# Twelve gate blocks a layer as three rounded-fp32 passes, with the residual rows kept in DRAM meanwhile

### What does this kernel compute?

```python
def mixer_block(x, ...):                     # x: 1 x 512 x 1024, fp32
    h = rmsnorm(x, attn_norm)
    proj = h @ w_in                          # columns: heads of A, latents of B, 2048 gate columns
    qa, ka, va, cq, ckv, kpe, glog = split(proj)
    ya = sliding_window_attention(...) @ w_oa    # 8 heads, window 128
    yb = causal_block_attention(...) @ w_ob      # 8 heads, full causal
    gates = sigmoid(glog + b_gate)
    ga, gb = gates[..., :1024], gates[..., 1024:]
    return (ga * ya + gb * yb) @ w_o

for l in range(2):
    x = x + mixer_block(x, ...)
    x = x + hier_moe(rmsnorm(x, ffn_norm[l]), ...)   # 32 experts, two per token
```

### Which lines change?

Twelve of the sixteen gate blocks of each layer, those in the attention, become three passes on rounded fp32 (F32R) parts: high by high, high by low, low by high. ScalarE makes the high part of a block's weights, GpSimd the low part. The low part of the activations moves to another place so that it survives; the high part is copied by ScalarE, during the projection, to where the residual rows X lie. X is stored to DRAM at the start of layer 2 (in layer 1 it is the input, already there) and loaded back in both layers when the gates are done. In the attention TensorE now issues scores, transposes and values of a step first, then all its gate steps.

```diff
+    x_dram = nc.dram_tensor("x_kept", (TT, P, D), F32).ap()
...
-        hT_lo = at("hT_lo", [P, KD, T], F32R, 80 * K)
+        hT_lo = at("hT_lo", [P, KD, T], F32R, 204 * K)
+        hT_kept = at("hT_hi_kept", [P, KD, T], F32R, 96 * K)
+        gw_hi = at("gate_w_hi", [P, 4, KD, P], F32R, 112 * K)
+        gw_lo = [None] + [at(f"gate_w_lo{c_}", [P, KD, 512], F32R, 16 * s_ * K) for c_, s_ in ((1, 0), (2, 3), (3, 2))]
...
# sync
+                    if l > 0:
+                        for tt in range(TT):
+                            sp.wait_ge(comb, TT * (l - 1) + tt + 1)
+                            sp.dma_start(x_dram[tt], X[:, tt, :]).then_inc(x_kept, 16)
...
+                    sp.wait_ge(gates_ps, JOBS)
+                    for tt in range(TT):
+                        sp.dma_start(X[:, tt, :], x_dram[tt] if l else x[0, tt * P:(tt + 1) * P, :]).then_inc(x_back, 16)
# scalar
+                        if i == TT and l > 0:
+                            act.wait_ge(x_kept, 16 * TT * l)
+                        if i >= TT:
+                            act.activation(hT_kept[:, i - TT, :], hT_hi[:, i - TT, :].bitcast(F32), ACT.Copy).then_inc(hT_cp, 1)
...
+                    def gate_hi(q):
+
+                        c, j = divmod(q, 4)
+                        if j == 0:
+                            act.wait_ge(w_in_dma[("g0", "g2", "g1", "g3")[c]], 16)
+                        act.wait_ge(gates_ps, max(MLA_JOBS, q - 3))
+                        act.activation(gw_hi[:, j, :, :], gate_raw(q), ACT.Copy).then_inc(gw_h, 1)
...
+                    act.wait_ge(bias_st, 16)
                     mla_rows(0)
...
                     mla_T(2)
+                    gate_hi(MLA_JOBS)
                     mla_T(3)
+                    gate_hi(MLA_JOBS + 1)
...
                             gate_tanh(done)
+                            if done + 2 < JOBS:
+                                gate_hi(done + 2)
# tensor
+                        if q >= MLA_JOBS:
+                            if k == 0:
+                                pe.wait_ge(hT_cp, KD)
+                                pe.wait_ge(gw_l, q - MLA_JOBS + 1)
+                            hi, lo = gw_hi[:, q % 4, k, :], gw_lo[q // 4][:, k, col:col + P]
+                            pe.matmul(b[:, :], hi, hT_kept[:, k, :], start=k == 0, stop=False)
+                            pe.matmul(b[:, :], hi, hT_lo[:, k, :], start=False, stop=False)
+                            ins = pe.matmul(b[:, :], lo, hT_kept[:, k, :], start=False, stop=k == KD - 1)
...
                     for s in range(STEPS):
-                        for part in range(3):
-                            if part == 0 and s < 16 and s % 2 == 0:
-                                scores_A(s)
...
-                            before = GATE_DONE[s - 1] if s else 0
-                            until = before + -(-(GATE_DONE[s] - before) * (part + 1) // 3)
-                            while done < until:
-                                gate_matmul(done)
-                                done += 1
+                        if s < 16 and s % 2 == 0:
+                            scores_A(s)
+                        if 16 <= s < NU:
+                            scores_B(s)
+                        if 0 <= s - 2 < NU:
+                            transposes(s - 2)
+                        if s % 2 and 0 <= s - 5 < NU:
+                            values(s - 5)
+                        while done < GATE_DONE[s]:
+                            gate_matmul(done)
+                            done += 1
# vector
+                        if i == 0:
+                            dve.wait_ge(x_back, 16 * TT)
                         dve.wait_ge(wo_ps, i + 1)
# gpsimd
+                    for q in range(MLA_JOBS, JOBS):
+                        pool.wait_ge(gw_h, q - MLA_JOBS + 1)
+                        col = q % 4 * P
+                        pool.tensor_tensor(gw_lo[q // 4][:, :, col:col + P], gate_raw(q), gw_hi[:, q % 4, :, :].bitcast(F32),
+                                           ALU.subtract).then_inc(gw_l, 1)
```

More of the change, by code:

```diff
@@ L248, in trunk @@
         rt = at("routing", [P, 512], F32, 186 * K)
-        pre_rel = at("rel_rows", [BUCKETS + 1, AH], F32, 204 * K)
-        pre_hot = at("hot_rows", [BUCKETS + 1, BIAS_W], F32, 205 * K)
-        pre_bias = at("bias_sb", [AH, BIAS_W], F32, 207 * K)
+        pre_rel = at("rel_rows", [BUCKETS + 1, AH], F32, 144 * K)
+        pre_hot = at("hot_rows", [BUCKETS + 1, BIAS_W], F32, 145 * K)
+        pre_bias = at("bias_sb", [AH, BIAS_W], F32, 147 * K)
         assert misc <= 204 * K and base + 221 * K <= nc.sbuf_usable_end, (misc, nc.sbuf_usable_end - base)
@@ L275, in trunk @@
                                         ("pre_dma", "pre_consts", "pre_bias", "pre_vec"))
-        cst_ld, bias_st, rows_ld, small_ld, out_st, moe_done, experts_done, entered, scattered = (
+        cst_ld, bias_st, rows_ld, small_ld, out_st, moe_done, experts_done, entered, scattered, x_kept = (
             ctx.enter_context(nc.semaphore(n)) for n in (
                 "consts_loaded", "bias_stored", "colrows_loaded", "small_loaded", "out_stored", "moe_done", "experts_done",
-                "layer_entered", "all_scattered"))
+                "layer_entered", "all_scattered", "x_kept"))
         c_ld = [ctx.enter_context(nc.semaphore(f"c{c_}_loaded")) for c_ in ("0a", "0b", "1", "2")]
@@ L299, in trunk @@
         late_ld = sem("late_loaded")
+        hT_cp, gw_h, gw_l, x_back = (sem(n) for n in ("hT_hi_copied", "gate_w_hi_ok", "gate_w_lo_ok", "x_back"))
         pj, pj_act, pj_ss, pj_rs, pj_dve, qn_ok, tpj, tp_read = (sem(n) for n in (
@@ L362, in gate_job, with gate_raw @@
             return (2, 0, 3, 2)[c_], j_ * P, gate_t[c_ // 2][:, j_, z_, :], 4 * (c_ // 2) + j_, z_, b_
+        def gate_raw(q):
+            slot_, col = gate_job(q)[0:2]
+            return slot(slot_).rearrange("p (k n) -> p k n", k=KD)[:, :, col:col + P]
         def col_rows(l):
@@ L609, in gate_tanh @@
                                        scale=0.5).then_inc(ge, 1)
+                    def gate_hi(q):
[4 more added lines that the diff above has]
+                        act.activation(gw_hi[:, j, :, :], gate_raw(q), ACT.Copy).then_inc(gw_h, 1)
                     def mla_T(tt):
+                        if tt == 0:
+                            act.wait_ge(hT_cp, KD)
                         for b in range(4):
@@ L649, in _ @@
                     mla_rows(3)
-                    act.wait_ge(bias_st, 16)
                     act.dma_start(bias[:, :, :], bass.AP(bias_dram.tensor, P - 1, [[BIAS_W - 1, P], [P * BIAS_W, AH], [1, 2 * P]]))\
@@ L961, in gate_matmul @@
                         slot_, col, _, _, _, b = gate_job(q)
-                        if q % 4 == 0 and k == 0:
+                        if q == 0 and k == 0:
                             pe.wait_ge(w_in_dma[("g0", "g2", "g1", "g3")[q // 4]], 16)
@@ L971, in gate_matmul @@
                                 pe.wait_ge(ge, q)
+                        if q >= MLA_JOBS:
[6 more added lines that the diff above has]
+                            ins = pe.matmul(b[:, :], lo, hT_kept[:, k, :], start=False, stop=k == KD - 1)
+                            if k == KD - 1:
+                                ins.then_inc(gates_ps, 1)
+                            return
                         w = slot(slot_).rearrange("p (k n) -> p k n", k=KD)
```

### Where does the old version spend its time?

The page is one execution under the profiler, slowest core; times in us unless marked ns, Lnnn a source line. Parts: engine busy times, 40 slices in busy tenths (PEclk is TensorE's granted clock), DMA queues, the critical chain, the costliest instruction groups (busy, mean ns, idle before and its releaser), DMA issues. The chain is left out here.

```text
span 1360.3 us, 15340 instructions
## 1 busy us (share of the span) xinstructions
PE 1174.6 (86%) x5344; PEld 661.7 (49%) x5344; DVE 575.7 (42%) x1275; ACT 464.5 (34%) x1107; POOL 335.3 (25%) x342
## 2 busy tenths in 40 slices
PE   6889999989995999888489899999899779997781
PEld 5754554557782444332167445455577624432230
DVE  5436763348553222112354467533593612221113
ACT  5123553352231333223342235534531323332220
POOL 5522000017411333221144220000372023332210
PEclk9989999999996999989889899999999879999996
DMA  7331310230449999999733013102306599999995
GB/s 263 88 83 31 124 62 1 63 123 21 185 169 359 410 409 411 411 411 413 275 136 113 11 31 124 63 7 56 124 21 274 192 359 410 410 411 411 411 386 199
DMA packets 89468, 287.83 MB, mean 212 GB/s; under 512 B 16397, under 2 KB 21604, under 8 KB 80160
## 3 DMA queue, kind: packets, MB, share of 16 engines
q1 hardware_dynamic: 75706, 263.16, 50.6%
q0 software_dynamic: 10240, 16.82, 3.3%
q10 hardware_dynamic: 3430, 6.71, 1.4%
HBM read 278.76 MB, written 24.64 MB: 223 GB/s over the span
## 5 line engine op out<-in xcount | busy, mean ns | idle before, releaser
L1250 PE MATMUL bank<-expert_gate_up,xeT 128*64 128x512 f32 x1024 | 242.5, 615 | 44.9 <-DMA expert_gate_up<-w_exp_up_dram 41.9
L973 PE MATMUL bank<-hT,ring 128*128 128x512 f32 x512 | 253.4, 603 | 2.5 <-ACT gate_tanh L608 1.6
L1726 DVE TENSOR_TENSOR gu<-bank,gu_half 64x512 f32<-64x512 f32 x64 | 43.7, 683 | 346.8 <-ACT gu_half L784 346.8
L1250 PEld LDWEIGHTS bank<-expert_gate_up,xeT 128*64 128x64 f32 x1024 | 81.3, 141 | 196.6 <-issue 131.1
L1828 POOL DMA_INDIRECT y_rows<-y_expert,idx_scatter x64 | 64.8, 1013 | 325.2 <-ACT y_expert L804 269.6
L1272 PE MATMUL bank<-expert_down,heT 128*64 128x512 f32 x512 | 124.0, 601 | 9.1 <-issue 2.1
L784 ACT ACTIVATE gu_half<-bank 64x512 f32<-64x512 f32 x64 | 38.0, 593 | 241.7 <-PE bank L1250 241.7
L1803 POOL TENSOR_TENSOR w_oab_lo<-ring,w_oab_hi 128x512 fp32r<-128x512 f32 x32 | 46.0, 1460 | 301.7 <-ACT w_oab_hi L701 301.7
L973 PEld LDWEIGHTS bank<-hT,ring 128*128 128x128 f32 x512 | 83.9, 191 | 64.2 <-issue 58.7
L1523 DVE TENSOR_REDUCE unit_stats<-bank 128x1 f32<-128x128 f32 (+3 forms) x64 | 31.4, 491 | 125.2 <-PE bank L1032 125.2
L1823 POOL DMA_INDIRECT gathered<-h_rows,idx_gather x64 | 65.9, 1029 | 63.2 <-issue 30.5
(11 more groups left out here) (195 smaller groups left out, 1979.7 us busy)
## 6 DMA issues: line engine op xcount, KB each, us to landing
expert_gate_up<-w_exp_gate_dram SPq DMA_DIRECT2D x64, 1024.0 KB, 18.3
expert_gate_up<-w_exp_up_dram SPq DMA_DIRECT2D x64, 1024.0 KB, 22.2
expert_down<-w_exp_down_dram SPq DMA_DIRECT2D x64, 1024.0 KB, 21.8
ring<-w_in_dram SPq DMA_DIRECT2D x10, 2048.0 KB, 10.3
ring<-w_o_dram SPq DMA_DIRECT2D x4, 2048.0 KB, 11.0
y_loaded<-y_rows SPq DMA_DIRECT2D x8, 1024.0 KB, 7.9
ring<-w_in_dram SPq DMA_DIRECT2D x4, 1024.0 KB, 9.8
ring<-w_ob_dram SPq DMA_DIRECT2D x2, 2048.0 KB, 7.6
```

The lines of the kernel that those rows point to most:

```text
L973: ins = pe.matmul(b[:, :], w[:, k, col:col + P], hT[:, k, :], start=k == 0, stop=k == KD - 1)
L1250: ins = pe.matmul(bank[2 + e % 2][n * SLOTS:(n + 1) * SLOTS, :], xeT[:, e % 2, c, n * SLOTS:(n + 1) * SLOTS], w[:, n * 4 + c], start=c == ...
```

### How long did it take before?

| what | value |
|---|---|
| time, median of 3 runs | 1360.53 us (1359.5 to 1362.44) |
| profiled execution: time, span | 1362.11 us, 1360.3 us |
| TensorE matmul busy, share of the span | 1174.6 us, 86% |
| VectorE, ScalarE, GpSimd busy | 575.7, 464.5, 335.3 us |
| granted TensorE clock, mean of the span | 0.954 |
| 815 to 850 us (attention, layer 2): PE, DVE, ACT, POOL busy | 33.75, 26.06, 19.81, 0.00 us |
| 880 to 910 us: PE, DVE, ACT, POOL busy | 29.81, 10.80, 11.99, 0.00 us |
| 910 to 940 us: PE, DVE, ACT, POOL busy | 29.81, 10.15, 10.68, 0.00 us |
| GpSimd low part of a weight piece, 128 x 512 | 1.46 us mean, x32 |
| expert_gate_up load in the chain that ended last | 7% of the span |

### Did it help?

Change in run time: +0.42%.

The changed kernel takes 1367.3 us (median of 20 runs, 1362.02 to 1371.8) against 1361.55 us before (1359.5 to 1363.3). The ratio is 1.0042, with an interval of 1.0033 to 1.0051: slower by 0.4%, where 1333 us was forecast.

The account below looks back on a forecast made before the run. TensorE was taken to bound the attention stage; a pure saving of about 37 us less 9 given back by window units, entry and copies made about 28 us, so 1333 us, between 1322 and 1350.

Parts of the forecast that it names:

- TensorE bounds the attention: Attention stage where the change acts: TensorE busy 29.8 of 30 us (910 to 940), VectorE 10.2, ScalarE 10.7.
- a gate step falls from 0.86 or 0.91 to 0.69 us: Attention's gate steps, 96 a layer: three rounded passes replace one fp32 matmul, saving 0.17 to 0.22 us each, about 37.
- The window units lose about 2 us a layer: Sliding-window units, 16 a layer: VectorE at 3.1 us a unit equals TensorE's new need, so about 2 us is lost.
- about 3.6 us: Sliding-window units: time a unit took before the change; TensorE alone would then need 3.1 us.
- a delay at the entry: Attention entry: GpSimd's first low part, an estimated 2.9 us from 1.46 us for half the elements, must be ready.
- The way to the other side: Attention: uncovered scores-to-transposes wait and splits delaying ScalarE and VectorE add 0.4 us per unit, 38 us, 1363 us; slower 0.04.
- The entry: Start of the attention stage: waiting for the first high part and GpSimd's low part costs 1 to 2 us a layer.
- the copies: Projection: eight more ScalarE copies fall there, costing perhaps 1 us a layer.
- the residual's traffic: Residual stored and loaded back, 2 MB each way: it has tens of microseconds before its use.
- The saving carries to the end: Expert stage after the attention, led by its weight loads: begins sooner by what is gained, so the saving is kept.

### Why was the prediction wrong?

The main cause: GpSimd's subtraction for the weights' low part, one instruction of 2.4 us per gate block, blocked VectorE's instructions on two inputs in SBUF, and in the sliding-window units those stand in the chain that TensorE waits for. With this work given to ScalarE, as a plain copy that leaves the subtraction out, the kernel took 1344.19 us instead of 1367.3, so it cost 23.1 us. The second cause is the new issue order, which cost 7.1 us more with GpSimd idle (1344.19 less 1337.05). The split depends on which is removed first: with the old order put back, GpSimd's instructions cost 17.8 us (1354.88 less 1337.05), and the order then has 12.4. Without both the kernel took 1337.05 us, 24.2 us below the kernel before. The saving was there, and the two causes together, 30.2 us, more than used it up.

**TensorE bounds the attention, and a gate step falls from 0.86 or 0.91 to 0.69 us: right, where TensorE stays the bound.** The causal part of a layer fell from 98.1 to 86.2 us; 1.4 us of that is the new order (87.6 us with the old one), 10.5 the passes. A part that is shown as bound by one engine stays so only while the others' chain is shorter, and for the window part I had counted only VectorE's own work.

**The window units lose about 2 us a layer, since VectorE becomes equal in rank: this step failed.** It added up VectorE's busy time, 3.1 us a unit, and left out that work on another engine can stretch VectorE's instructions, and that with the new order TensorE has nothing to do between scores and transposes while a unit's chain runs. The forecast amounts to a window part (from its first scores to the first causal scores) somewhat shorter than the 48.8 us of before; with neither cause it is 45.5 us, which is near to it. Measured were 62.5 us, 17 us a layer worse. GpSimd's instructions make up 11.8 us of it (62.5 against 50.7 us with the low parts written by ScalarE), the order the other 5.1 (50.7 against 45.5). Twice 17 is more than the 30.2 us by the times, since the kernels with ScalarE's copies enter the attention about 3 us later a layer and the new order shortens the causal part by 1.4. The remaining 4 us of the distance from 1333 to 1367 are there without either cause: 24.2 us were saved and not 28. The "about 3.6 us" a unit, too, is that of the last three pairs (7.0, 7.4 and 7.0 us for two units); the mean over all 16 was 3.05.

**GpSimd was costed only as a delay at the entry, 2.9 us: the wrong place.** It took 2.4 us, and at the entry TensorE waited 0.73 us a layer for it. Its cost lay in what it held up. In a run that added just such instructions to the kernel before, nothing else, the window parts grew by 4.5 and 4.2 us, and the time by 22.6 us; most of the rest fell ahead of the attention, where the changed kernel's subtractions held up nothing so large. The Trainium skill, page "SBUF — State Buffer", section "Who interferes with whom", says that a VectorE instruction with two SBUF inputs contends with a GpSimd instruction that reads SBUF, and that the later one blocks fully, while `tensor_reduce` never contends on trn2. The trace agrees: in one of the three pairs of window units a layer that took over 10 us, a VectorE instruction on 128 x 2 elements took 1.98 instead of 0.16 us and ended with GpSimd's. In the next such pair a reduction that began 0.12 us after GpSimd's instruction took its usual 0.69, and the two-input instruction behind it, 1.55 us, was held until GpSimd's end at 855.26 (start us, us, engine, line):

```profile
852.88 2.38 POOL L1846 TENSOR_TENSOR gate_w_lo<-ring,gate_w_hi 128x1024 fp32r<-128x1024 f32 x1 [14.64 <-ACT gate_w_hi L638]
...
853.00 0.69 DVE L1556 TENSOR_REDUCE unit_stats<-probs 128x2 f32<-128x512 f32 x1
...
853.72 1.55 DVE L1558 SCALAR_TENSOR_TENSOR unit_stats<-unit_stats,neg_sink 128x2 f32<-128x2 f32 x1
```

A hold costs only where the chain is waited for. In the causal part GpSimd also held VectorE (a normalisation of 128 x 128 elements took 2.15 us at 904.86, 0.29 elsewhere), and TensorE had no idle time of 0.5 us or more there until its last transposes.

**What one hold costs.** A pair of window units with one took 10.2 us (a long pair), one without 7.2 (a short pair). The stretch of VectorE's small instruction is 1.82 us. Behind it TensorE idled 2.73 us in place of 0.91, and its next six passes took 2.50 us (841.39 to 843.89), where six in the same place of a short pair took 1.59 (832.07 to 833.66): another 0.9 us, for passes 0.42 us apart instead of 0.23. Together that is 2.7 of the 3.0 us. In the other two long pairs of that layer the stretch was 1.4 us and the idle time 2.30. The mean granted clock was 0.90 from 820 to 870 us, and 1.00 through the attention with the low parts written by ScalarE. The Trainium skill, page "TensorE: Matmul & The Clock Gate", section "HAM oscillation — how this bites in real kernels", describes a loop whose waits throw the clock back to its low level each time round; the trace agrees. GpSimd subtracts four times in the window part of layer 2 (at 818, 836, 853 and 870 us), and the granted clock lies under 1.00 in four places of it, each some microseconds later (820 to 828, 840 to 844, 856 to 864 and 872 to 880 us).

**The way to the other side, 0.4 us more in each of 96 units, 1363 us: near in time, only partly in mechanism.** The uncovered wait between scores and transposes is real, 0.91 us in a short pair. But it struck only the 32 window units of the two layers, and in the kernel before with nothing but the new order it gave 1364.9 us against 1360.73. What it named of the splits was their work, and no harm of ScalarE's twelve splits a layer shows: with a second copy a block on ScalarE, in place of GpSimd's subtraction, the kernel was faster, though it entered the attention 3 us later.

**The entry, the copies and the residual's traffic: small, as said, or smaller.** The first window scores came at 144.2 us against 145.2 before, so the copies in the projection delayed nothing that shows. At the entry TensorE waited 0.73 us a layer for the first low part, where 1 to 2 were put. The loads of X landed in 12.3 to 14.5 us in layer 2, issued from 967 to 972, and the first use is at 1029.8. None of the three was run alone.

**The saving carries to the end: right.** In layer 2 from the last causal scores the kernel before needs 396 us to its end (1360.3 less 964.4), without both causes 396 as well (1335.6 less 939.6), and the changed kernel 398 (1363.1 less 965.0).

Open: why the changed kernel's runs spread over 10 us and, with the old order put back, over 11, while the kernel before spreads over 4. The clock's drops may be the reason. With the old order put back, the two executions at 1350 us had a mean clock of 0.953 and 0.954, the four above 1357 us 0.946 to 0.948. That they go together does not show which causes which. The 2 us after the attention are open as well.

### What carries over to other kernels?

Before work is given to an idle engine, ask which instructions of others it can hold up, and find out whether these stand in a chain that is waited for: 2.4 us of an otherwise idle GpSimd cost 3 us of TensorE at each of three places a layer. If it must run there, cut it short: in eight pieces, with the old order, it was 1.2 us longer a block and the kernel about 12 us faster than with whole ones. At 1342.55 us against 1360.73 before, that kernel keeps the whole computation and most of the saving. And when the filler work of a loop becomes shorter, or is moved behind the consumer, reckon anew what covers each wait: here keeping the old order would have been worth 7 to 12 us.

### What did the runs show of the hardware?

I had not expected that an instruction of 128 x 2 elements waits for a GpSimd instruction almost to its end (1.98 us, and 2.02 in two other kernels), nor that two larger ones in a row are each held by a GpSimd instruction (3.89 and 3.79 us for 1.76). I had also not expected a loss of clock behind one idle time of TensorE: after 2.73 us without work the next passes started 0.42 us apart instead of 0.23 and took 0.9 us more, while behind waits of 0.91 us they kept to 0.23.
